# Grouped attention: one group's rows ahead of the scores, the other groups' rows made by GpSimd during them

## The diff under test

The sums of squares of each head are made in the projection: ScalarE squares each stored tile, VectorE sums it, and a kept tile `sums` carries them on. `phase_gqa` makes rows by groups (three query heads and their key head): VectorE makes the eight row tiles of group 0, and attention begins. GpSimd makes the 24 tiles of groups 1 to 3 with the same function while attention runs, and asks itself for most of their loads. Each is turned at the end of an odd step, in the next of the two PSUM banks of the transposes. The cross-attention inputs get buffers of their own, and two of their four query loads are issued by GpSimd.

```diff
@@ class Attn
+            self.first.append(self.first[u] + (self.n(u) + 511) // 512 + (u in self.extra))
+    def extra_mm(self, e, u):
+        if u in self.extra:
+            i = self.first[u + 1] - 1
+            e.wait_ge(*self.lo.at(i - 1))
+            self.extra[u].mm(e, self.P.ps[:, 4 + i % 2, :]).then_inc(*self.t.inc())
+    def extra_hi(self, e, u):
+        if u in self.extra:
+            i = self.first[u + 1] - 1
+            e.wait_ge(*self.t.at(i + 1))
+            self.extra[u].hi(e, self.P.ps[:, 4 + i % 2, :]).then_inc(*self.hi.inc())
+    def extra_lo(self, e, u):
+        if u in self.extra:
+            i = self.first[u + 1] - 1
+            e.wait_ge(*self.hi.at(i + 1))
+            self.extra[u].lo(e, self.P.ps[:, 4 + i % 2, :]).then_inc(*self.lo.inc())
 # last in each engine's step u:
+            self.extra_mm(e, u - 3)
+            self.extra_lo(e, u - 3)
+            self.extra_hi(e, u - 3)
@@ phase_qkv_in
+    def sums_v(e, i):
+        b, t = i // 8, i % 8
+        e.wait_ge(*sq.at(i + 1))
+        e.tensor_reduce(sums[:, t, 4 * b:4 * b + 4], squares[i % 4][:].rearrange("p (h d) -> p h d", d=64), AXL.X, ALU.add
+                        ).then_inc(*summed.inc())
+            e.wait_ge(*ev_v.at(i + 1))
+            if i >= 4:
+                e.wait_ge(*summed.at(i - 3))
+            e.activation(squares[i % 4][:], st[i % 4][:, 0:256], ACT.Square).then_inc(*sq.inc())
@@ class GroupedRows
+    def load(self, e, n):
+        g, rows, p = n // 8, slice(n % 8 * 128, n % 8 * 128 + 128), self.pr[n % 4]
+        if n >= 4:
+            e.wait_ge(*self.ready(n - 4))
+        for dst, c in ((p[:, 0:3, :], g * 192), (p[:, 3, :], 768 + g * 64)):
+            src = self.prD[rows, c:c + (192 if c < 768 else 64)]
+            e.dma_start(dst, src.rearrange("p (h d) -> p h d", d=64) if c < 768 else src).then_inc(*self.landing(n).dma())
+    def rows(self, e, n, own, done):
...
+        for part, i0 in ((slice(0, 3), 3 * g), (slice(3, 4), 12 + g)):
+            m = e.tensor_tensor(p[:, part, :], p[:, part, :], bc(self.inv[:, t, i0:i0 + part.stop - part.start],
+                                                                [128, part.stop - part.start, 64]), ALU.mult)
+        m.then_inc(*own.inc())
+        e.wait_ge(*own.now())
+        e.tensor_tensor(p[:], p[:], self.gains[:], ALU.mult).then_inc(*own.inc())
...
+        for i, (x, y) in enumerate(((xa, cv), (xb, sv), (xa, sv), (xb, cv))):
+            m = e.tensor_tensor(tv[i], x, y, ALU.mult)
+        m.then_inc(*own.inc())
+        e.wait_ge(*own.now())
+        if n >= 3:
+            e.wait_ge(*self.turned(n - 3))
+        e.tensor_tensor(d5[:, :, :, 0, :], tv[0], tv[1], ALU.subtract)
+        e.tensor_tensor(d5[:, :, :, 1, :], tv[2], tv[3], ALU.add).then_inc(*own.inc())
+        e.wait_ge(*own.now())
+        e.tensor_copy(d[:, :, 1, :], d[:, :, 0, :]).then_inc(*done.inc())
+    def turn(self, e, n, bank):
+        e.wait_ge(*self.ready(n))
+        d = self.d[n % 3]
+        for j in range(4):
+            m = e.transpose(bank[:, j * 128:(j + 1) * 128], d[:, j, :, :].rearrange("p a d -> p (a d)"), self.P.ident[:])
+        return m
+    def turn_hi(self, e, n, bank):
+        return e.activation(self.at(n)[0], bank.rearrange("p (h t) -> p h t", h=4), ACT.Copy)
+    def turn_lo(self, e, n, bank):
+        qk, k_lo = self.at(n)
+        q = qk[64:128, 0:3, :]
+        e.tensor_tensor(q, bank[64:128, 0:384].rearrange("p (h t) -> p h t", h=3), q.bitcast(F32), ALU.subtract)
+        return e.tensor_tensor(k_lo, bank[:, 384:512], qk[:, 3, :].bitcast(F32), ALU.subtract)
@@ phase_gqa
+    def unit(n):
+        return 24 * (n // 8 - 1) + 2 * (n % 8) + 2
+    extra = {unit(n): GroupRows(gr, n) for n in range(8, 32)}
     def sync(e):
+        for n in range(4):
+            gr.load(e, n)
+        gr.tables(e)
+        e.dma_start(vr, prD[:, 1024:1280].rearrange("(t p) n -> p t n", p=128)).then_inc(*v_in.dma())
+        for n in range(4, 12):
+            gr.load(e, n)
     def vector(e):
+        gr.inverses(e)
         for t in range(NT):
+            gr.rows(e, t, P.dve, gr.rows_v)
             if t:
+                first_v(e, t - 1)
+            if t >= 6:
+                half = slice(4 * t - 24, 4 * t - 20)
+                e.wait_ge(*v_hi.at(t - 5))
+                e.tensor_tensor(vS[:, half, :, 64:128], v5[:, half], vS[:, half, :, 0:64].bitcast(F32), ALU.subtract
+                                ).then_inc(*v_lo.inc())
+        first_v(e, NT - 1)
     def gpsimd(e):
+        gr.gain_rows(e)
+        for n in range(8, 32):
+            gr.rows(e, n, P.pool, gr.rows_g)
+            if n + 4 < 32:
+                gr.load(e, n + 4)
```

More of the change, by code:

```diff
@@ L1232, with __init__ @@
 class Attn:
-    def __init__(self, P, heads, nk, terms, value, dst, ready, twice, mask=None, npb=4, gate=None):
+    def __init__(self, P, heads, nk, terms, value, dst, ready, twice, mask=None, npb=4, gate=None, extra=None):
         self.P, self.mask, self.nk, self.gate, self.twice = P, mask, nk, gate, twice
+        self.extra = extra or {}
         self.terms, self.value, self.dst, self.ready = terms, value, dst, ready
@@ L1258, in __init__ @@
         for u in range(self.N):
-            self.first.append(self.first[u] + (self.n(u) + 511) // 512)
+            self.first.append(self.first[u] + (self.n(u) + 511) // 512 + (u in self.extra))
         self.s, self.neg, self.exp, self.rec = (P.sem("a_" + n) for n in ("s", "neg", "exp", "rec"))
@@ L1472, in scalar, with __init__ @@
                 self.exp_a(e, u)
+            self.extra_hi(e, u - 3)
 class CrossParts:
-    def __init__(self, P, cq, cS, mk, mv, cqD, mkD, mvD):
+    def __init__(self, P, cq, cS, mk, mv, cqD, mkD, mvD, late="dma"):
         self.P, self.cq, self.cqD, self.mkD, self.mvD = P, cq, cqD, mkD, mvD
@@ L1482, in __init__ @@
         self.cS, self.mS, self.vS = cS, P.pair("mS", [128, 4, 256]), P.sb("mvS", [128, 2, 4, 128], F32R)
-        self.c_in, self.mk_in, self.mv_in = P.dsem("cq_in"), P.dsem("mk_in"), P.dsem("mv_in")
+        self.c_in, self.mk_in, self.mv_in = P.dsems("cq_in", 2) + P.dsems("cq_late", 2, late), P.dsem("mk_in"), P.dsem("mv_in")
         self.m_hi, self.m_lo, self.q_hi, self.q_lo = (P.sem(n) for n in ("m_hi", "m_lo", "q_hi", "q_lo"))
@@ L1487, in load, with load_keys, load_queries @@
     def load(self, e):
+        self.load_keys(e)
+        for h in range(4):
+            self.load_queries(e, h)
+    def load_keys(self, e):
         for lo in (0, 64):
             e.dma_start(self.mk[lo:lo + 64, :, :], self.mkD.rearrange("(h p) t -> p h t", p=64)).then_inc(*self.mk_in.dma())
-            for h in range(4):
-                e.dma_start(self.cq[h][lo:lo + 64, :], self.cqD[h * 64:h * 64 + 64, :]).then_inc(*self.c_in.dma())
         e.dma_start(self.mv[:], self.mvD.rearrange("(k p) t -> p k t", p=128)).then_inc(*self.mv_in.dma())
+    def load_queries(self, e, h):
+        if h >= 2:
+            e.wait_ge(*self.q_lo.at(h - 1))
+        for lo in (0, 64):
+            e.dma_start(self.cq[h][lo:lo + 64, :], self.cqD[h * 64:h * 64 + 64, :]).then_inc(*self.c_in[h].dma())
     def v4(self, j):
@@ L1512, in queries_a @@
     def queries_a(self, e, h):
-        e.wait_ge(*self.c_in.landed(8))
+        e.wait_ge(*self.c_in[h].landed(2))
         e.activation(self.cS[:, h, :], self.cq[h], ACT.Copy, scale=0.125).then_inc(*self.q_hi.inc())
@@ L1537, in phase_cross @@
     P = Phase(K)
-    cq, cS = P.sb("cq", [128, 4, T]), P.sb("cS", [128, 4, T], F32R)
+    cq, cS = P.ring("cq", 4, [128, T]), P.sb("cS", [128, 4, T], F32R)
     mk, mv = P.sb("mk", [128, 4, 256]), P.sb("mv", [128, 2, 256])
-    cr = CrossParts(P, [cq[:, h, :] for h in range(4)], cS, mk, mv, cqD, mkD, mvD)
+    cr = CrossParts(P, [cq[h][:] for h in range(4)], cS, mk, mv, cqD, mkD, mvD)
     at = Attn(P, 4, lambda h: 256, cr.terms, cr.value, lambda k: at.place(yD[768:1024, :], k), cr.ready, K.twice)
@@ L2092, in phase_moe, with phase_qkv_in @@
     P.run(sync, tensor, vector, scalar, gpsimd)
-def phase_qkv_in(K, hD, g, w_in, prD, cqD):
+def phase_qkv_in(K, hD, g, w_in, prD, cqD, sums):
     P = Phase(K)
@@ L2099, in phase_qkv_in @@
     tr = Turned(P, hD, NT, uT, g=g)
-    mm, ev_v, ev_a = P.sem("mm"), P.sem("ev_v"), P.sem("ev_a")
+    mm, ev_v, ev_a, sq = P.sem("mm"), P.sem("ev_v"), P.sem("ev_a"), P.sem("sq")
     W = Weights(P, [wview(w_in)[:, :, c:c + 256] for c in range(0, 1536, 256)], 8, 256,
@@ L2104, in phase_qkv_in @@
     r_out = P.dsems("r_out", 4)
+    squares = P.ring("squares", 4, [128, 256])
+    summed = P.sem("summed")
     def sync(e):
@@ L2131, in tensor @@
             if i >= 4:
-                e.wait_ge(*(ev_v.at(i - 3) if i < 44 else ev_a.at(i - 43)))
+                e.wait_ge(*ev_v.at(i - 3))
             for k in range(8):
@@ L2149, in vector @@
                 e.wait_ge(*r_out[i % 4].landed(i // 4))
+                e.wait_ge(*sq.at(min(i - 3, 32)))
```

(225 more changed lines are left out.)

## The program it belongs to

```python
proj = u @ at_w_in[j]
q = proj[..., :o1].reshape(B, T, N_Q_HEADS, HEAD_DIM)
kk = proj[..., o1:o2].reshape(B, T, N_KV_HEADS, HEAD_DIM)
vv = proj[..., o2:o3].reshape(B, T, N_KV_HEADS, HEAD_DIM)
cq = proj[..., o3:]
q = apply_axial_rope(rms_norm(q, at_q_norm_g[j]), cos, sin)
kk = apply_axial_rope(rms_norm(kk, at_k_norm_g[j]), cos, sin)
main = blocked_gqa(q, kk, vv)
cross = memory_cross_attn(cq, mem_n, w_mem_kv[i])
h = h + jnp.concatenate([main, cross], axis=-1) @ w_out[i]
```

## The kernel as it stood

| what | us |
|---|---|
| median of 3 runs | 4454.89 (4449.83 to 4456.53) |
| profiled execution | 4450.94, span 4449.1 |
| projection's last matmul starts | 1678.94 |
| first load of `phase_gqa` issued | 1682.16 |
| VectorE's first work of `phase_gqa` | 1691.05 |
| first scores | 1782.05 |

### Profiler output for the unedited kernel

One profiled execution on the slowest core, in us unless ns is written; L12 is line 12 of the kernel. 1 busy time (PEld: TensorE's weight loads), 2 busy tenths in 40 slices (PEclk: granted clock), 3 DMA queues, 4 the chain that ended last, 5 costly groups with the idle time before them and its releaser, 6 DMA issues. The chain is left out here.

```text
span 4449.1 us, 51901 instructions
## 1 busy us (share of the span) xinstructions
PE 3658.4 (82%) x20190; PEld 3188.3 (72%) x20190; DVE 2712.3 (61%) x3565; ACT 1971.1 (44%) x2950; POOL 664.0 (15%) x493
## 2 busy tenths in 40 slices
PE   7998687575999693999839998796777899968787
PEld 6787566465999593898629997584666898856666
DVE  6454498437888527887358887533564205658834
ACT  4222111414777402887227776343653222237722
POOL 2343000001111002000120110220212332210012
PEclk8999798797999796999869999898998999988888
DMA  4333412445999411100358998311022522245360
GB/s 143 104 109 109 149 71 76 154 169 197 396 397 397 156 65 58 35 12 15 133 202 340 395 397 288 135 67 36 16 85 99 149 90 85 86 142 167 122 208 38
DMA packets 318875, 677.53 MB, mean 152 GB/s; under 512 B 58343, under 2 KB 215271, under 8 KB 301224
## 3 DMA queue, kind: packets, MB, share of 16 engines
q1 hardware_dynamic: 289304, 565.41, 35.3%
q0 software_dynamic: 29328, 108.81, 7.3%
HBM read 551.59 MB, written 122.55 MB: 152 GB/s over the span
## 5 line engine op out<-in xcount | busy, mean ns | idle before, releaser
L1764 DVE TENSOR_TENSOR w_lo<-w_raw,w_hi 128x1536 fp32r<-128x1536 f32 (+1 forms) x344 | 646.2, 1905 | 103.6 <-ACT w_hi L1758 99.3
L1758 ACT ACTIVATE w_hi<-w_raw 128x1536 fp32r<-128x1536 f32 (+1 forms) x352 | 563.9, 1607 | 180.1 <-PE ps L188 175.2
L186 PE MATMUL ps<-uT_hi,w_hi 128*128 128x512 f32 (+1 forms) x1008 | 402.7, 400 | 25.3 <-DVE w_lo L445 15.3
L187 PE MATMUL ps<-uT_lo,w_hi 128*128 128x512 f32 (+1 forms) x1008 | 395.6, 392 | 0.0
L188 PE MATMUL ps<-uT_hi,w_lo 128*128 128x512 f32 (+1 forms) x1008 | 395.3, 392 | 0.0
L186 PE MATMUL ps<-w_hi,xT_hi 128*128 128x384 f32 x1024 | 347.7, 340 | 5.9 <-DVE xT_lo L1896 5.9
L188 PE MATMUL ps<-w_hi,xT_lo 128*128 128x384 f32 x1024 | 344.8, 337 | 0.0
L187 PE MATMUL ps<-w_lo,xT_hi 128*128 128x384 f32 x1024 | 344.4, 336 | 0.0
L186 PE MATMUL ps<-w_hi,y_hi 128*128 128x512 f32 x640 | 253.2, 396 | 77.1 <-DVE w_lo L385 77.1
L186 PE MATMUL ps<-w_hi,uT_hi 128*128 128x256 f32 x960 | 268.6, 280 | 0.0
L188 PE MATMUL ps<-w_hi,uT_lo 128*128 128x256 f32 x960 | 268.4, 280 | 0.0
(11 more groups left out here) (485 smaller groups left out, 8935.6 us busy)
## 6 DMA issues: line engine op xcount, KB each, us to landing
w_raw<-in_exp_w_gate SPq DMA_DIRECT2D x128, 768.0 KB, 10.7
w_raw<-in_exp_w_up SPq DMA_DIRECT2D x128, 768.0 KB, 8.4
w_raw<-in_exp_w_down SPq DMA_DIRECT2D x96, 1024.0 KB, 8.1
w_raw<-in_ssd_w_in SPq DMA_DIRECT2D x21, 1024.0 KB, 6.1
rows<-csD SPq DMA_DIRECT2D x8, 2048.0 KB, 11.0
KD<-kst POOLq DMA_DIRECT2D x12, 1024.0 KB, 4.2
K<-KD SPq DMA_DIRECT2D x12, 1024.0 KB, 4.8
y_raw<-yD SPq DMA_DIRECT2D x24, 512.0 KB, 8.3
```

The lines of the kernel that those rows point to most:

```text
L186: e.matmul(out, a.hi, b.hi, start=start, stop=False)
L187: e.matmul(out, a.hi, b.lo, start=False, stop=False)
L1758: e.activation(wsp[n % NSPLIT].hi[:, 0:w], raw[n % NRAW][:, 0:w], ACT.Copy).then_inc(*w_hi.inc())
L1764: e.tensor_tensor(o.lo[:, 0:w], raw[n % NRAW][:, 0:w], o.hi[:, 0:w].bitcast(F32), ALU.subtract).then_inc(*done.inc())
```

## On the chip

The kernel now needs 0.72% less time.

The changed kernel takes 4419.98 us (4415.5 to 4422.24, 4 runs) where the kernel before took 4455.71 us (4 runs). The ratio is 0.9928, with a 95% interval of 0.9912 to 0.9945: 32 us faster, between 24 and 39. The profiled execution took 4422.24 us, its span 4420.3 us.

The account below looks back on a forecast made before the run. VectorE was taken to bound the stage before the scores and TensorE to bound attention. 4454.9 us, less 50 before the scores, plus 24 in attention, gave 4428 us, 8 times in 10 between 4412 and 4447.

Parts of the forecast that it names:

- the front: Stage before the first scores: twelve of sixteen head rows, squares and sums leave VectorE; 50 us saved.
- the second of its two terms: In attention: 24 turned tiles give back 1 us each, 24 us in all.
- the row tile: Before the scores: about fifteen VectorE passes at 0.272 us stay per row tile, 4.1 us.
- The start: Row making before the scores starts near 1694, as the tables are asked for later; first scores at 1732.
- squares and sums fit beside a full TensorE: In the projection: TensorE is full, the other two engines mostly free, so squares and sums can move there; no cost given.
- a chain of VectorE's and ScalarE's work: In attention: from one extra copy to the next, subtractions, maxima, division, exponential, copy and hand-overs take 7.1 us a pair, not 6.1.
- the 0.5 that the forecast gave TensorE alone: In attention: TensorE alone would pay some 0.5 us per turned tile, 12 us.
- GpSimd's interference: In attention: GpSimd's products slow VectorE's subtractions, also reading PSUM; some 30 us more, near 4465 us; no chance of its own.
- GpSimd also kept ahead: In attention: GpSimd needs an estimated 7 us a tile, starts three tiles ahead and should not hold TensorE up.

## Looking back

### Why the prediction was right on the time and wrong on the mechanism in attention

**The main cause.** The kernel is 32 us faster (ratio 0.9928) because the front, where VectorE makes rows while TensorE mostly idles, fell from 99.9 to 41.3 us, and attention, where TensorE is full, grew by only 26.1 us. The forecast was 4428 us with a range of 4412 to 4447; 4420 was measured. That it came so near is in part luck: the second of its two terms is right in size for another reason than the one given.

**The front: right in kind, too small.** The forecast took 50 us off; it was 58.6. The mis-sized term was the row tile, priced at 4.1 us from about fifteen VectorE passes of 0.272 us. It took 3.54. Its twelve passes add up to only 3.85 us, and they overlap their ends: passes of 0.28 to 0.29 us start 0.21 us apart. Over eight tiles that is 4.5 of the 8.6 us. The start was put at 1694, 11.8 us behind the stage's first load, because the tables are asked for later; it was 1691.06, 10.1 us behind it. The forecast's own sum, 1694 and 36 us, is 1730 and not the 1732 that it gives for the first scores. With the squares alone moved to the projection the front lost 13.3 us and the kernel 11 us; the other 45.3 us come with the rest of the change, the twelve heads that wait above all.

**The projection pays nothing.** The forecast that squares and sums fit beside a full TensorE held: the projection took 181.9 us before and 181.3 after.

**Given back in attention: nearly the right size, the wrong mechanism.** A tile's turn is four transposes on TensorE, a copy on ScalarE and two subtractions on VectorE, in between the work of a pair of attention's units. The forecast had 24 us, from a chain of VectorE's and ScalarE's work of 7.1 us a pair. A pair does take 6.93 us where it took 5.99, but that chain does not set it. Its link from the exponential to the extra copy on ScalarE is slack: ScalarE idles 13.5 us before these copies until TensorE has made the transposes. VectorE idles 29.1 us before the extra subtractions, and TensorE is busy 19.35 of 20 us. With one transpose instead of four per tile the pair fell to 6.60 us, which a chain that keeps all its work on VectorE and ScalarE could not show. With the query heads' rest left out it fell to 6.455, and TensorE's waits for that rest were gone. So each of the 24 tiles costs TensorE 0.44 us of transposes, close to the 0.5 that the forecast gave TensorE alone, and 0.475 us at a PSUM bank, which the forecast did not have. A unit's transposes use two banks in turn, and the extra tile is a third use: the second half of the next unit's transposes meets the bank that the extra tile still holds. That is 10.6 and 11.4 us; the slower start of attention adds 1.4 (below). Some 2.7 us of the 26.1 are not placed.

The Trainium skill, Perfetto Trace Analysis, in "Optimization Strategy", reads a gap that repeats on the engine that should be saturated as a sign that there may not be enough SBUF or PSUM for the next tile. The trace agrees: 24 equal gaps of 0.2 us, all before the same instruction.

**GpSimd's interference, the strongest way to a slower kernel, did not come.** VectorE's subtraction with one operand in PSUM took 680 ns beside GpSimd and 682 without. With the turns left out and GpSimd still making all rows, the kernel took 4392.7 us and a pair 6.02 us, though GpSimd was busy 53.30 of 60 us; with GpSimd idle later in the same run a pair took 6.01. The pair of 5.99 in the kernel before is no sign of GpSimd either: with the squares alone moved, where GpSimd does nothing in attention, the first four pairs took 6.01 to 6.03. (The forecast's own figure for this case was off: 30 us on top of 4428 are 4458, not 4465.) The slowdown seen in the old front, 1497 ns in the mean, was one of products with both operands in SBUF, and the next product, with GpSimd's ended, takes 0.68 us:

```profile
1697.64 1.77 POOL L2276 TENSOR_TENSOR p<-pr,cos 128x512 f32<-128x512 f32 x1 [7.87 <-DVE pr L2253]
1698.20 1.77 DVE L2262 TENSOR_TENSOR p<-pr,sin 128x512 f32<-128x512 f32 x1
1699.89 0.68 DVE L2263 TENSOR_TENSOR p<-pr,sin 128x512 f32<-128x512 f32 x1
```

In the changed kernel one such pair meets just before the first scores, and there GpSimd is the slower of the two: its product with the gains took 1.59 us at 1720.27 beside VectorE's subtraction of two SBUF tiles (1.26 us at 1720.02), and 0.73 us at 1728.27.

The Trainium skill, SBUF — State Buffer, in "Who interferes with whom", says that a VectorE instruction with two SBUF inputs contends with a GpSimd instruction that reads SBUF, and that one with at most one such input, outside VectorE's two-port modes, does not. Both traces agree, with 1497 ns for the one and 680 for the other.

GpSimd also kept ahead: a tile took it 6.2 us (its first products 1727.43 and 1733.62), against 6.93 for the pair that uses it; it waited 66.0 us in all for TensorE to turn older tiles, and TensorE shows no wait for it.

### What to carry to other kernels

Preparation that runs on one engine while the limiting engine idles is worth putting off into that engine's busy stage if a free engine can do it; the price is then what the limiting engine does itself and what it has to wait for. When work is slipped into a software pipeline, ask which buffer it borrows and who meets it next: here the borrowed bank cost as much as the work. A chain of engine times that adds up to the measured period is not yet the cause; look at which engine idles in it, and for whom it waits.

### What the runs showed of the hardware

The attention that starts earlier starts at a lower clock. Before, TensorE made 16 transposes shortly ahead of the first scores (3.68 us from 1776.96). The matmuls behind the first took 0.40 us each at first, and the granted clock from 1782.05 to 1791.30 was 0.82. After, it made four (1.09 us from 1719.35) and had been busy 6.14 of the 20 us up to 1720, at a granted clock of 0.50. The matmuls took 0.63 us each, and the granted clock from 1722.23 to 1731.50 was 0.54, between the 1.2 and 2.4 GHz levels, with the lower for most of it.

From the first scores to the first product with the values it took 12.41 us before (1782.05 to 1794.46), 13.80 after (1722.23 to 1736.03) and 13.81 with the turns left out. So the start accounts for 1.4 us of the 3.0 us that attention without turns takes more than before. With the squares alone moved, the matmuls also began at 0.63 us, but the granted clock of the first 9.3 us was 0.85 and the stretch took 12.93 us; its attention took 348.9 us against 347.1, without any GpSimd work in it. What makes up the rest in either run is not shown.
